# One-core encoder trunk: another order of work in the first norm, the state space heads, the attention and the router, and a fused pass for the attention scores

### What is the reference?

```python
# x: (1, 256, 1024) f32, two layers. Layer 0: HGRN2 heads (A) and Mamba-2 heads (B), dense SwiGLU.
# Layer 1: neighbourhood attention, then top-2-of-8 expert SwiGLU. Both end in a gated input embedding.
h = rmsnorm(x, e_norm_mix_pre[j])
u = h @ e_w_in[j]                        # its last 16 columns are the step sizes of the 8 B heads, both ways
q_a, ff_a, fb_a, i_a, g_a, z_b, xbc_b, dtf_b, dtb_b = _split(u, EVEN_SPLITS)
o_a = hgrn2_mixer(q_a, ff_a, fb_a, i_a, g_a, lb_all[li], e_a_norm[j])
o_b = mamba2_mixer(z_b, xbc_b, dtf_b, dtb_b, e_conv_w[j], e_conv_b[j], e_A_log[j], e_dt_bias[j], e_D[j], e_b_norm[j])
x = x + rmsnorm(jnp.concatenate([o_a, o_b], axis=-1) @ e_w_out[j], e_norm_mix_post[j])
...
# neighborhood_attention, 16 heads of 64; every row of the token grid is in reach, columns are masked
s = jnp.einsum('bhjqd,rbhjkd->bhjqrk', qb, kr).astype(jnp.float32) * scale      # scale = 64 ** -0.5
s = jnp.where(valid, s + bias.astype(jnp.float32)[None], -jnp.inf)
pr = jax.nn.softmax(s.reshape(Bsz, H, n_cb, NA_COL_BLOCK, kh * NA_KEY_COLS), axis=-1)
o = jnp.einsum('bhjqrk,rbhjkd->bhjqd', pr, vr)
...
# moe_swiglu
logits = (h @ w_router).astype(jnp.float32)
top_val, top_idx = lax.top_k(logits, TOP_K)
wts = jax.nn.softmax(top_val, axis=-1)
for e in range(N_EXPERTS):
    out = out + gates[..., e:e + 1] * swiglu(h, w_gate[e], w_up[e], w_down[e])
```

### Which lines change?

- First norm: the norm's row scales come ahead of the column constants on VectorE, the turned tiles go to banks 4 to 7, ScalarE evacuates the first pair ahead of the first rounding, VectorE makes the low part of the first pair, then that of the first weight units, then the other pairs.
- Step sizes: the product is formed turned (16 rows by 256 tokens), copied, and turned back; its weights are split one round later.
- State space heads: decays, scores and spread products of two heads come earlier.
- Attention: one instruction per half head (256 columns) forms (scores + bias) times -1/8 and its minimum; the bias table is scaled by 8 beforehand, and the exponential takes scale -1. The first scores come between the two halves of the last projection unit pair; the low parts of the turned output come two heads later; the first 12 products of the output projection come ahead of the last heads' output.
- Router: VectorE copies the first two turned tiles, ScalarE the others; weight units are rounded earlier; TensorE reads the number of items after the items that are always there.

```diff
@@ -191,6 +191,7 @@
         wfac = sb("wfac", [P, 2, 8], F32, s0)
+        dtT = cin[0:16, 0, 2:2 + SEQ]
         dtc = sb("dtc", [P, NT, 16], F32, s0)
@@ -295,6 +296,7 @@
         TURN_BANKS[4] = [B[4], B[5], B[6], B[2]]
+        TURN_BANKS[0] = B[4:8]
         RAW_TURNS = {2: 1, 3: 2, 4: 3, 6: 5}
@@ -536,6 +536,8 @@
                     keep(w, [[2 * lv, nb], [0, lv]], off + lv - 1, -1)
+            pool.dma_start(wdt[:, :, :], rows(e_w_in, 0, KT, DT_COL, 16)).then_inc(S["wdt_in"], 16)
+            load_gain(0)
             pool.memset(epsc[:, :], EPS)
@@ -626,7 +628,7 @@
                                 ap=[list(whole.ap[0]), [-1, RPB_H]])
-            link(pool.tensor_copy(tab_r[:, :], backwards))
+            link(pool.tensor_scalar(tab_r[:, :], backwards, C_HD ** 0.5, None, ALU.mult))
             pool.dma_start(rev, tab_r[:, :]).then_inc(S["tab_out"], 16)
@@ -730,13 +732,12 @@
                   lambda t, hf: vgz[:, hf, t, :])
+            act.wait_ge(S["vcol_ready"], 1)
+            turned(0, V_GAIN["mix0"], (0,))
             round_hi(0)
-            act.wait_ge(S["vcol_ready"], 1)
-            turned(0, V_GAIN["mix0"])
+            turned(0, V_GAIN["mix0"], (1, 2, 3))
             act.wait_ge(S["ident_ready"], 1)
             A(ident_all[:, :], ident[:, :], ACT.Copy)
-            act.wait_ge(S["wdt_in"], 16)
-            A(wdt_hi[:, :, :], wdt[:, :, :], ACT.Copy).then_inc(S["wdt_hi_done"], 1)
@@ -794,7 +795,12 @@
                     evac_group(c - 1)
+                if c == 3:
+                    act.wait_ge(S["dtT_mm"], 1)
+                    A(dtT[:, :], B[5][0:16, 0:SEQ], ACT.Copy).then_inc(S["dtT_copied"], 1)
                 if c == 1:
+                    act.wait_ge(S["wdt_in"], 16)
+                    A(wdt_hi[:, :, :], wdt[:, :, :], ACT.Copy).then_inc(S["wdt_hi_done"], 1)
@@ -855,6 +861,8 @@
             A(Bt, B[5][:, :], ACT.Copy).then_inc(S["bt_copied"], 1)
+            decays(2)
+            decays(3)
             act.wait_ge(S["inverse_a"], 1)
@@ -871,7 +879,7 @@
             for h in range(B_HEADS):
-                if h >= 2:
+                if h >= 4:
                     decays(h)
@@ -977,10 +985,11 @@
-            for c in range(6):
+            for c in range(5):
                 ahead(U_QKV + 2 * c + 2 + SPLIT)
-                if c >= 4:
+                if c == 4:
                     v_evac(c)
+            ahead(U_WOUT1 + 2)
             for i in range(C_HEADS + 1):
@@ -988,9 +997,11 @@
                     for t in range(NT):
-                        ins = A(pr[i % 2][:, t, :], sc[i % 2][:, t, :], ACT.Exp, bias=nmax[:, i, t:t + 1],
+                        ins = A(pr[i % 2][:, t, :], sc[i % 2][:, t, :], ACT.Exp, scale=-1.0, bias=nmax[:, i, t:t + 1],
                                 accum_out=den[:, t, i:i + 1])
                         ins.then_inc(S["e_done"], 1)
+                    if i == 0:
+                        v_evac(5)
                 if i:
@@ -1013,10 +1024,11 @@
-            for j in range(4):
+            for j in (2, 3):
                 act.wait_ge(S["hF_turned"], j + 1)
                 A(hF[:, 2 * j:2 * j + 2, :], HF_BANKS[j][:, :].rearrange("p (k t) -> p k t", k=2),
-                  ACT.Copy).then_inc(S["hF_copied"], 1)
+                  ACT.Copy).then_inc(S["hF_second"], 1)
+            ahead(U_MOE + 2)
             act.wait_ge(S["lgT_done"], 1)
@@ -1026,7 +1038,6 @@
             A(r1[:, 1, :, 0:1], r1[:, 0, :, 0:1], ACT.Exp).then_inc(S["top_exp"], 1)
-            ahead(U_MOE + 2)
             p_turned_hi(1)
@@ -1268,6 +1279,7 @@
+            norm(0)
             dve.wait_ge(S["vcol_t"], 1)
@@ -1278,13 +1290,9 @@
             ins.then_inc(S["gates_done"], 1)
-            norm(0)
-            turned(0, V_GAIN["mix0"], (0, 1))
+            turned(0, V_GAIN["mix0"], (0,))
             ahead(1)
-            turned(0, V_GAIN["mix0"], (2, 3))
-            dve.wait_ge(S["wdt_hi_done"], 1)
-            TT(wdt_lo[:, :, :], wdt[:, :, :], wdt_hi[:, :, :].bitcast(F32), ALU.subtract).then_inc(S["wdt_lo_done"], 1)
-
+            turned(0, V_GAIN["mix0"], (1, 2, 3))
             def lower_bounds():
@@ -1441,6 +1449,8 @@
                 if c == 1:
+                    dve.wait_ge(S["wdt_hi_done"], 1)
+                    TT(wdt_lo[:, :, :], wdt[:, :, :], wdt_hi[:, :, :].bitcast(F32), ALU.subtract).then_inc(S["wdt_lo_done"], 1)
                     lower_bounds()
@@ -1492,6 +1502,7 @@
             scores(0)
+            scores(1)
             dve.wait_ge(S["root_a"], 1)
@@ -1509,7 +1520,7 @@
             for h in range(B_HEADS):
-                if h:
+                if h >= 2:
                     scores(h)
@@ -1641,12 +1652,13 @@
-            for c in range(6):
+            for c in range(5):
                 ahead(U_QKV + 2 * c + 2 + SPLIT)
...
                     qk_evac(c)
+            ahead(U_WOUT1 + 1)
@@ -1661,25 +1673,33 @@
                     dve.wait_ge(S["e_done"], 2 * (h - 1))
-                link(STT(sc[h % 2][:, :, :].rearrange("p t s -> p (t s)"), B[2 * (h // 2 % 2) + h % 2][:, :], C_HD ** -0.5,
-                         bias[:, h, :, :].rearrange("p t s -> p (t s)"), ALU.mult, ALU.add))
-                dve.tensor_reduce(nmax[:, h, :], sc[h % 2][:, :, :], AX.X, ALU.max, negate=True).then_inc(S["nm_done"], 1)
+                for t in range(NT):
+                    ins = dve.tensor_tensor_reduce(sc[h % 2][:, t, :], B[2 * (h // 2 % 2) + h % 2][:, t * SEQ:(t + 1) * SEQ],
+                                                   bias[:, h, t, :], -C_HD ** -0.5, 3e38, ALU.add, ALU.min,
+                                                   nmax[:, h, t:t + 1])
+                ins.then_inc(S["nm_done"], 1)
                 if h:
                     normalise(h - 1)
-                if h in (6, 10, 14):
-                    turned(5, None, ((h - 6) // 4,))
+                if h in (8, 12, 15):
+                    turned(5, None, (h // 4 - 2 if h < 15 else 2,))
             normalise(C_HEADS - 1)
+            ahead(U_WOUT1 + 2)
             turned(5, None, (3,))
...
             add_eps(2 * 4)
+            for j in range(2):
+                dve.wait_ge(S["hF_turned"], j + 1)
+                dve.tensor_copy(hF[:, 2 * j:2 * j + 2, :],
+                                HF_BANKS[j][:, :].rearrange("p (k t) -> p k t", k=2)).then_inc(S["hF_first"], 1)
             inverse_roots(2 * 4)
...
                     .then_inc(S["xg_ready"], 1)
+            ahead(U_MOE + 2)
             dve.wait_ge(S["lg_done"], 1)
@@ -1748,9 +1768,8 @@
             gather_evac(1, (2,))
+            gather_evac(1, (3,))
             p_turned_lo(1)
-            gather_evac(1, (3,))
-            ahead(U_MOE + 2)
             dve.memset(B[2][:, :], 0.0)
@@ -2075,15 +2091,18 @@
                     ins.then_inc(S["unit_used"], 1)
+                    if c == 3 and hf == 0:
+                        pe.wait_ge(S["dtT_copied"], 1)
+                        for t in range(NT):
+                            ins = pe.transpose(B[5][:, t * 16:(t + 1) * 16], dtT[:, t * P:(t + 1) * P], ident[0:16, 0:16])
+                        ins.then_inc(S["dt_mm"], 1)
                 if c == 2:
...
                     pe.wait_ge(S["wdt_lo_done"], 1)
-                    for t in range(NT):
-                        for kt in range(KT):
-                            l = [v[:, kt, t * P:(t + 1) * P] for v in hT]
-                            ins = mm3(B[5][:, t * 16:(t + 1) * 16], l, [wdt_hi[:, kt, :], wdt_lo[:, kt, :]],
-                                      t == 0 and kt == 0, kt == KT - 1)
-                    ins.then_inc(S["dt_mm"], 1)
+                    for kt in range(KT):
+                        ins = mm3(B[5][0:16, 0:SEQ], [wdt_hi[:, kt, :], wdt_lo[:, kt, :]],
+                                  [v[:, kt, :] for v in hT], kt == 0, kt == KT - 1)
+                    ins.then_inc(S["dtT_mm"], 1)
                 if c >= JOB_ROUND0:
@@ -2129,7 +2148,8 @@
-
+            rbc(2)
+            rbc(3)
             pe.wait_ge(S["conv_silu"], 2)
@@ -2167,7 +2187,7 @@
             for h in range(B_HEADS):
-                if h + 2 < B_HEADS:
+                if 2 <= h and h + 2 < B_HEADS:
                     rbc(h + 2)
@@ -2203,14 +2223,15 @@
-            def square(u0, m):
+            def square(u0, m, begun=False):
...
                         half_turned(m, hf)
-                        tokens_still(u, 4, 4 * hf, [(B[2 * c + t], t, 0) for t in range(NT)], hT,
+                        ts = range(1, NT) if begun and c == 0 and hf == 0 else range(NT)
+                        tokens_still(u, 4, 4 * hf, [(B[2 * c + t], t, 0) for t in ts], hT,
                                      hf == 0, hf == 1, t0_sem="t0_products" if hf == 1 and c == 1 else None) \
@@ -2296,6 +2317,17 @@
+
+            def attn_scores(p):
+                if p >= 2:
+
+                    pe.wait_ge(S["nm_done"], 2 * (p - 1))
+                for t in range(NT):
+                    for e in range(2):
+                        r = slice(C_HD * e, C_HD * (e + 1))
```

(45 more changed lines are left out.)

### What did one profiled run look like?

One profiled execution on the slowest core, in us unless ns is written; L12 is line 12 of the kernel. 1 busy time (PEld: TensorE's weight loads), 2 busy tenths in 40 slices (PEclk: granted clock), 3 DMA queues, 4 the chain that ended last, 5 costly groups with the idle time before them and its releaser, 6 DMA issues.

```text
span 1644.6 us, 22051 instructions
## 1 busy us (share of the span) xinstructions
PE 1556.6 (95%) x8047; PEld 1315.9 (80%) x8047; DVE 1297.7 (79%) x1178; ACT 1070.5 (65%) x1037; POOL 76.9 (5%) x103
## 2 busy tenths in 40 slices
PE   6998999999897789999999999999999999999996
PEld 5986789998795467888888888888888888878875
DVE  4696575666646569889889889889889889889885
ACT  5556553434735557777777777777777777767774
POOL 3062110000000100000000000000000000000000
PEclk9997799999998899999999999999999999999999
DMA  9430386554553038999999999999999999999960
GB/s 307 154 128 26 128 218 206 178 206 168 169 180 128 8 103 304 380 373 359 377 330 341 384 373 359 376 331 345 383 372 357 376 332 353 374 343 339 383 256 26
DMA packets 201691, 445.27 MB, mean 271 GB/s; under 512 B 7182, under 2 KB 29946, under 8 KB 201642
## 3 DMA queue, kind: packets, MB, share of 16 engines
q1 hardware_dynamic: 199434, 437.34, 74.2%
q0 software_dynamic: 2208, 7.27, 1.8%
HBM read 443.51 MB, written 1.08 MB: 270 GB/s over the span
## 4 chain that ended last, share of the span: by engine, by line
PE 83%; DVE 10%; ACT 3%; issue 3%; DMA 1%; SPq 0%; DVEq 0%; POOL 0%; ACTq 0%
PE bank L1935 81%; DVE lo L1172 3%; ACT hi L681 1%; PE bank L2435 1%; DMA raw<-in_e_w_in 1%; DVE x L1235 1%; PE bank L2334 1%; DVE xn L1247 1%; DVE hT_lo L1225 0%; DVE nmax L1666 0%; DVE acc L1805 0%; ACT hT_hi L726 0%; DVE sc L1664 0%; DVE cout L1419 0%; ACT xn L703 0%
## 5 line engine op out<-in xcount | busy, mean ns | idle before, releaser
L1172 DVE TENSOR_TENSOR lo<-raw,hi 128x2048 fp32r<-128x2048 f32 x415 | 950.9, 2297 | 209.4 <-ACT hi L681 209.1
L681 ACT ACTIVATE hi<-raw 128x2048 fp32r<-128x2048 f32 x415 | 796.5, 1921 | 353.9 <-PE bank L1935 350.9
L1935 PE MATMUL bank<-hi,he_hi 128*128 128x512 f32 x896 | 354.9, 396 | 4.2 <-DVE lo L1172 3.2
L1935 PE MATMUL bank<-hi,he_lo 128*128 128x512 f32 x896 | 349.8, 390 | 0.0
L1935 PE MATMUL bank<-lo,he_hi 128*128 128x512 f32 x896 | 349.4, 390 | 0.0
L1935 PEld LDWEIGHTS bank<-hi,he_hi 128*128 128x128 f32 x896 | 168.7, 188 | 39.3 <-DVE lo L1172 4.9
L1935 PEld LDWEIGHTS bank<-hi,he_lo 128*128 128x128 f32 x896 | 168.4, 188 | 35.9
L1935 PEld LDWEIGHTS bank<-lo,he_hi 128*128 128x128 f32 x896 | 168.9, 188 | 33.5
L1935 PE MATMUL bank<-hT_hi,hi 128*128 128x256 f32 x640 | 183.0, 286 | 2.2 <-DVE hT_lo L1225 1.3
L1935 PE MATMUL bank<-hT_lo,hi 128*128 128x256 f32 x640 | 182.2, 285 | 0.0
L1935 PE MATMUL bank<-hT_hi,lo 128*128 128x256 f32 x640 | 182.1, 285 | 0.0
(11 more groups left out here) (422 smaller groups left out, 1541.1 us busy)
## 6 DMA issues: line engine op xcount, KB each, us to landing
raw<-in_o_w_exp_gate SPq DMA_DIRECT2D x112, 1024.0 KB, 5.3
raw<-in_o_w_exp_up SPq DMA_DIRECT2D x112, 1024.0 KB, 5.4
raw<-in_o_w_exp_down SPq DMA_DIRECT2D x112, 1024.0 KB, 5.2
raw<-in_e_w_in SPq DMA_DIRECT2D x16, 1024.0 KB, 8.0
raw<-in_o_w_qkv SPq DMA_DIRECT2D x12, 1024.0 KB, 5.2
raw<-in_e_w_ffn_gate SPq DMA_DIRECT2D x11, 1024.0 KB, 5.4
raw<-in_e_w_ffn_up SPq DMA_DIRECT2D x11, 1024.0 KB, 5.4
raw<-in_e_w_ffn_down SPq DMA_DIRECT2D x11, 1024.0 KB, 5.6
```

The costliest lines, as they stand in the source:

```text
L681: A(hi[u % SPLIT][:, :], raw[u % RAW][:, :], ACT.Copy).then_inc(S["hi_ready"], 1)
L1172: TT(lo[u % SPLIT][:, :], raw[u % RAW][:, :], hi[u % SPLIT][:, :].bitcast(F32), ALU.subtract).then_inc(S["lo_ready"], 1)
L1935: return pe.matmul(o, l, r, start=first, stop=last, skip_group_check=True)
```

### How fast was the old version?

| what | value |
|---|---|
| median of 3 runs | 1649.34 us (1646.32 to 1650.62) |
| profiled execution, its own time | 1646.32 us |
| span of the profile | 1644.6 us |
| TensorE busy | 1556.6 us (95%) |
| VectorE busy | 1297.7 us (79%) |
| ScalarE busy | 1070.5 us (65%) |
| HBM read | 443.51 MB |

### Faster or slower?

The edit saved 1.8% of the run time.

The kernel after takes 1620.23 us (median of 4 runs, 1616.17 to 1620.86) against 1648.59 us (median of 4, 1646.32 to 1650.62) before: ratio 0.9823, 95% interval 0.9802 to 0.9844, or 28.4 us less. The profiled execution took 1620.29 us with a span of 1618.6 us, 26.0 us under that of before.

A forecast was written before the change was run, and what follows sets the result against it. It took TensorE as busy nearly all the time from 22 us, so time saved before the expert stage comes off the total: 3.5 + 5 + 11 + 1.5 + 3 = 24 us, from 1649.3 to 1625.5 us, range 1615 to 1637.

The forecast's parts named there:

- the 10 us forecast ahead of it: The forecast savings in stretches before the attention: start 3.5 us, step sizes 5 us, state space heads 1.5 us.
- The attention, forecast as 11 us: Attention, 16 heads in 48 us: fused score passes save 8 us, moved work 3 us, as TensorE waits less for VectorE.
- the 8 us that it was to give: Attention: two fused passes a head at about 0.85 us replace 0.685 + 0.687 us, saving 0.5 us a head.
- only 3 us for all the moved work: Attention: later turned low parts, first scores and twelve output products moved into gaps save 4 us, of which 3 counted.
- The step sizes, forecast as 5 us: Step sizes: 24 products of 256 columns, 6.9 us, and two small transposes replace 48 of 16 columns, 12.3 us.
- The start, forecast as 3.5 us: Kernel start: the low part of the first weights follows the rounding at once, so TensorE begins earlier than 22.1 us.
- The state space heads, forecast as 1.5 us: State space heads: decays and scores made earlier save 1.5 us.
- The router, forecast as 3 us: Router, 593 to 622 us, TensorE idle about 7.5 us: units rounded earlier and VectorE copies save 3 us.
- The rival: Attention: fused instruction takes 1.3 us a half head, VectorE needs 20 us more, kernel about 1656 us; chance of slower 0.03.

### Why was the prediction right?

The forecast was 1625.5 us, 24 us less, in a range of 1615 to 1637; measured were 1620.2 us, 28.4 us less. The direction and the size were right, but the terms of the sum were not. The attention gave 22 us in place of 11, and the 10 us forecast ahead of it left nothing between these two traces. That the two errors cancel, one of +11 us and one of -10 us, is luck. (The sum as written, 1649.3 less 24, is 1625.3 us; and TensorE was not busy nearly all the time from 22 us on, as the forecast began: in the attention it stood still for 15 of 48 us.)

**The main cause of the measured outcome** is that TensorE waits far less in the attention, and so keeps its full clock. That stretch, from the second half of the projection's last pair of weight units to the last run of 104 products, took 58.96 us before and 36.74 us after, 22.22 of the 26.0 us between the two traces. Of these, 13.54 us are idle time of TensorE (18.85 to 5.31 us), and 8.68 us are busy time for the same 210 product records (40.11 to 31.43 us), as the granted clock rose from 0.80 to 1.00, that is, from stretches at 1.2 GHz between those at 2.4 GHz to 2.4 GHz throughout. Before, the clock was at 0.50 from 518 to 526 us, after 4.3 us in which TensorE had been busy for 1.18:

```profile
511.99:516.29 4.30, 1.18 (x10) 1.09 (x12) 2.29 (x1) 4.28 (x4) 0.00 (x0) 0.99 0.69 243
518.00:526.00 8.00, 5.26 (x22) 3.38 (x22) 6.58 (x17) 5.10 (x18) 0.00 (x0) 0.50 0.34 124
```

The Trainium skill, "TensorE: Matmul & The Clock Gate", section "HAM oscillation — how this bites in real kernels", describes a kernel whose TensorE drops to half clock again and again because waits part its bursts of products; this trace agrees, with 0.50 behind such gaps and 1.00 where they are short.

**Which part did it.** The attention's length with parts of the change:

| kernel | attention, us | clock | kernel, us |
|---|---|---|---|
| before | 58.96 | 0.80 | 1648.59 |
| before, with the fused pass alone | 51.80 | 0.84 | 1642.07 |
| before, with the low parts later alone | 47.93 | 0.93 | 1638.82 |
| after, low parts early again | 45.16 | 0.91 | 1629.3 |
| after, first scores late again | 42.67 | 0.88 | 1622.08 |
| after, without the fused pass | 42.64 | 0.97 | 1624.55 |
| after | 36.74 | 1.00 | 1620.23 |

The order did most: all the moved work without the fused pass gave 16.3 of the 22.2 us. Moving three pairs of small passes of VectorE (the low parts of the turned output) from behind heads 6, 10 and 14 to behind 8, 12 and 15 gave 11.0 us alone and 8.4 us as the last part added; the fused pass gave 7.2 us alone and 5.9 us as the last; the early first scores 5.9 us as the last. Both parts that were tried in both ways gave less as the last than alone, so the parts close some of the same gaps. The twelve early products of the output projection were not tried by themselves.

**The attention, forecast as 11 us.** The size of the fused pass was right: 0.42 us a half head forecast from a two-operand pass of that width, 0.420 us measured, and in the chain two of them are 0.34 us apart, so they cost about 0.76 us in place of 1.3 to 1.4. For the 8 us that it was to give, the runs show 5.9 to 7.2 us. The step that failed is the one that took only 3 us for all the moved work, which gave 16.3 us. It counted the moved work as its own microseconds. A wait of VectorE for ScalarE of 5.8 us in all stood in the rows I used, and I read it as 5.8 us of an engine with spare time. It held the next head's scores and probabilities behind it, left TensorE without work for up to 4.1 us at a time, and the clock then fell for the work after it. The clock of 0.76 stood in the table of the page before, and I put no price on it.

**The step sizes, forecast as 5 us.** Their products went from 48 of 16 columns to 24 of 256 columns, and I multiplied counts by mean durations, 12.3 against 6.9 us. But products overlap: the records are 0.26 us long and 0.11 us apart, and the wide ones 0.28 us long and 0.12 us apart, so it was 5.3 against 2.9 us. With the old products put back alone, the convolution behind them came 2.5 us later (1.7 to 2.6 us against the four kernels traced with the new ones), and the kernel took 1623.16 us, 2.9 us more, within the noise of the totals. The term was mis-sized by a factor of two. The Trainium skill, "Perfetto Trace Analysis", section "Identifying the Most-Contended Engine", says that the busy share of products is no good measure of how close TensorE is to its roofline, because they are pipelined. That they are pipelined this trace shows too, with 0.26 us of record for each 0.11 us of time.

**The start, forecast as 3.5 us.** TensorE's stream begins at 19.56 in place of 22.17 us, 2.6 us earlier. The mechanism was right: the low part of the first weights follows the rounding at once, 0.03 us behind it in place of 2.3 us. I overlooked that the first products also need the second pair's low parts, 0.80 us more on VectorE. And 1.2 of the 2.6 us were no step of the forecast: the rounding itself begins at 14.40 in place of 15.58 us. Before, it waited for the first weight unit, which landed 10.7 us after its issue; after, that takes 8.2 us. The change also issues two small loads of GpSimd later (the step sizes' weights and a gain), which stood at 4.15 and 5.05 us, beside the first unit's. That this is why the unit lands sooner is not shown, but all five kernels with the later loads begin the rounding at 14.2 to 14.7 us, and the three others at 15.4 to 15.6 us.

**The gains ahead of the attention did not reach it in this pair.** The start and the step sizes put the convolution 3.3 us earlier (102.91 to 99.63 us), but the attention began at 506.29 and 507.07 us. Part of the loss is the wander of the clock from one execution to the next: a run of 114 products took 20.10 in place of 18.48 us, and one of 1300 products in the feed-forward part 184.18 in place of 182.11 us, while other kernels with the same code there had 18.47 and 182.12 us. Over all traces the attention began at 506.3 to 511.6 us in the three kernels with the old code ahead of it, and at 503.0 to 507.6 us in the four with the new one, so by the means some 2.6 us of the 10 forecast arrive. The medians are 28.4 us apart and the two traces only 26.0 since the trace of the kernel before is of its fastest run, 1646.32 us.

**The state space heads, forecast as 1.5 us.** Here the sign seems wrong. The stretch took 52.9 us before (143.11 to 195.98 us) and 53.7 us after (141.45 to 195.10 us), with the clock at 0.70 and 0.71. In all, three kernels with the old order took 50.8 to 52.9 us, and five with the new one 52.4 to 55.8 us; the fastest of each, at 0.80 and 0.81, are 50.8 and 52.4 us. TensorE's wait for VectorE's `kT` in it rose from 2.5 to 4.9 us. So by the traces the moved work there cost about 1 to 2 us. No run tried it alone.

**The router, forecast as 3 us.** From the last run of attention products to the item loop it took 80.37 us before and 75.91 us after, 4.5 us less. Three kernels with the old order there took 79.8 to 81.9 us, five with the new one 75.9 to 76.9 us. The largest part of it is the wait of TensorE for the low part of a weight unit, 3.2 us before and 0.5 us after, since that unit is now rounded while the router still works. The mechanism was the forecast one. Which of the moves in this part counts most was not tried.

**The rival**, a fused instruction far slower than its size (1.3 us a half head, 1656 us in all), fell at once by the 0.42 us in the trace.

### What carries over to other kernels?

Where the clock in a stretch is well below 1, price each gap of TensorE twice, once for itself and once for the slower work behind it, and look for the small instruction that waits ahead of others on a third engine: here three pairs of passes of 0.42 us, put one or two heads later, were worth more than a fused pass that saved VectorE about 9 us. Take what TensorE spends from the start-to-start spacing in the timeline, never from count times mean duration. And read parts of a change from their own stretches, since totals of these runs wandered by 4 us and more, as much as some of the parts gave. Where the change moves work across a stretch's edge, set the edge ahead of it and see that both stretches hold the same number of products, 210 here.

### What did the runs show of the hardware that was not expected?

The granted clock fell while TensorE had no gap at all. Behind the 48 products of 16 columns it stood at 0.57 from 62 to 66 us in the kernel before, with TensorE busy for 4.00 of 4.00 us, and at 0.61 and 0.54 from 58 to 66 us with the old products put back in the new kernel. All four kernels traced with the narrow products had this fall, and none of the four with the wide ones had it: the clock was 1.00 up to 66 us in each. (Behind 66 us, where TensorE waits for VectorE, two of these four fall as well, to 0.87 and 0.89 from 66 to 74 us.) So a full share of busy time in the records does not show that the full clock is kept; what TensorE did before the fall was the narrow products, each with a weight load of its own. Why they bring it was not tried.

The fused pass cost no more than a plain two-operand pass: 0.420 us for 256 columns with one operand in a bank, and its minimum comes with a read of 0.084 us that the next pass overlaps, as two passes stand 0.34 us apart.
